# Bringing x and B to token rows by DMA transposes in place of TensorE transposes and VectorE copies

### Which function is being tuned?

```python
proj = u @ w_in                                    # u: 2048 tokens x 1024 a core
z, xbc, dt_raw, g_b, g_c, h = jnp.split(proj, SPLITS, axis=-1)
xbc, new_ssd_conv = causal_dwconv(xbc, st_ssd_conv, ssd_conv_w, ssd_conv_b)   # 4 taps over tokens
xbc = jax.nn.silu(xbc)
xs, bs, cs = jnp.split(xbc, [D_SSD, D_SSD + SSD_GROUPS * SSD_STATE], axis=-1)  # 1024, 256, 256 features
...
xd = (x * dt[..., None])
states = jnp.einsum('bcsgn,bcsgr,bcsgrp->bcgrpn', bc, decay_s, xd)             # sums over tokens: x and B by token rows
```

### What does the change do?

SyncE issues a DMA transpose for each of the ten tiles once its silu is done, and counts their landing on `d_xT`. TensorE's transposes and VectorE's copies of these tiles are gone. The first tap of tile m waits for the landing of tile m - 3 in place of the end of its transposes on TensorE, and SyncE waits for all ten before the gate. SyncE's four small stores of the stage keep their order among themselves and now stand between the transposes.

```diff
@@ sync_program @@
-    for q in range(3):
-        e.wait_ge(s.a_p2b, p2_place_sx(q) + 1)
-        e.dma_start(out=d.xbc_s[:, 2, q * 512:(q + 1) * 512], in_=b.p2sx[:]).then_inc(s.d_p2sx, 16)
+    e.wait_ge(s.v_p1n, NT)
+    e.wait_ge(s.p_p1T, NT)
+    for m in range(11):
+        if m < 10:
+            src = b.p2acc[m % 3][:].bitcast(BF16)[:, 0:T] if m < 8 else b.BT[:, m - 8, :]
+            out = b.x_tok[:, :, m * 128:(m + 1) * 128] if m < 8 else b.B_tok[:, :, (m - 8) * 128:(m - 7) * 128]
+            e.wait_ge(s.a_p2sil, m + 1)
+            e.dma_start_transpose(out=out, in_=src).then_inc(s.d_xT, 16)
+        if m in (2, 6, 10):
+            q = m // 4
+            e.wait_ge(s.a_p2b, p2_place_sx(q) + 1)
+            e.dma_start(out=d.xbc_s[:, 2, q * 512:(q + 1) * 512], in_=b.p2sx[:]).then_inc(s.d_p2sx, 16)
     e.wait_ge(s.a_p2b, p2_place_xl() + 1)
     e.dma_start(out=d.xbc_p.rearrange("r (m p) -> (r m) p", m=12), in_=b.xclT[:]).then_inc(s.d_p2sx, 16)
+    e.wait_ge(s.d_xT, 16 * 10)
     gate(e, s, 1)
@@ tensor_program @@
-    def xbc_to_tokens(m):
-        pv = ps.p2T[:].bitcast(BF16)
-        src = b.p2acc[m % 3][:].bitcast(BF16)[:, 0:T] if m < 8 else b.BT[:, m - 8, :]
-        e.wait_ge(s.a_p2sil, m + 1)
-        if m >= 1:
-            e.wait_ge(s.v_p2T, m)
-        for c in range(NCH):
-            last = e.transpose(pv[:, c * 128:(c + 1) * 128], src[:, c * 128:(c + 1) * 128], b.ident_b[:])
-        last.then_inc(s.p_p2T, 1)
...
-        if 0 <= it - 3 < 10:
-            xbc_to_tokens(it - 3)
@@ scalar_program, first_tap @@
         if 3 <= m < 11:
-            e.wait_ge(s.p_p2T, m - 2)
+            e.wait_ge(s.d_xT, 16 * (m - 2))
@@ vector_program @@
-    def xbc_to_tokens(m):
-        e.wait_ge(s.p_p2T, m + 1)
-        out = b.x_tok[:, :, m * 128:(m + 1) * 128] if m < 8 else b.B_tok[:, :, (m - 8) * 128:(m - 7) * 128]
-        e.tensor_copy(out, ps.p2T[:].bitcast(BF16).rearrange("p (c f) -> p c f", c=NCH)).then_inc(s.v_p2T, 1)
...
-        if 0 <= it - 3 < 10:
-            xbc_to_tokens(it - 3)
```

More of the change, by code:

```diff
@@ L334, in __init__ @@
         self.l_p2z, self.a_p2tap, self.v_p2acc, self.a_p2sil = sem("l_p2z"), sem("a_p2tap"), sem("v_p2acc"), sem("a_p2sil")
-        self.p_p2T, self.v_p2T = sem("p_p2T"), sem("v_p2T")
+        self.d_xT = sem("d_xT")
         self.v_p2s, self.a_xsT, self.d_p2sx = sem("v_p2s"), sem("a_xsT"), sem("d_p2sx")
```

### Where does the old version spend its time?

The page is one execution under the profiler, slowest core; times in us unless marked ns, Lnnn a source line. Parts: engine busy times, 40 slices in busy tenths (PEclk is TensorE's granted clock), DMA queues, the critical chain, the costliest instruction groups (busy, mean ns, idle before and its releaser), DMA issues.

```text
span 1157.6 us, 19115 instructions; the slowest of 8 cores (1151.3 to 1157.6 us)
## 1 busy us (share of the span) xinstructions
PE 1035.6 (89%) x6210; PEld 498.5 (43%) x6210; DVE 738.0 (64%) x881; ACT 605.1 (52%) x1116; POOL 180.2 (16%) x278
## 2 busy tenths in 40 slices
PE   3679968798887879799899889999999999999997
PEld 1345533343443434344344344444444444444443
DVE  3669996778696968664899555555555556322222
ACT  4649864665757666642667255555555555211111
POOL 3420100212212121210233211111111110000000
PEclk9789988989898989899999899999999999999999
DMA  8534400101112121166898523333333331233331
GB/s 233 149 55 75 66 2 2 29 2 30 20 32 46 38 46 20 46 119 197 279 322 295 152 67 60 58 59 60 58 56 56 56 55 28 98 111 109 115 116 46
DMA packets 38535, 100.28 MB, mean 87 GB/s; under 512 B 5959, under 2 KB 7991, under 8 KB 38407
## 3 DMA queue, kind: packets, MB, share of 16 engines
q1 hardware_dynamic: 22455, 68.09, 18.2%
q0 software_dynamic: 15984, 30.97, 16.5%
HBM read 103.47 MB, written 26.99 MB: 113 GB/s over the span
## 4 chain that ended last, share of the span: by engine, by line
PE 75%; DVE 7%; ACT 7%; issue 5%; DMA 3%; POOL 2%; SPq 0%; ACTq 0%; DVEq 0%; POOLq 0%
PE Fb L879 3%; PE Fa L879 3%; PE Fe L879 3%; PE Fd L879 3%; PE Fh L879 3%; PE Fc L879 3%; PE Ff L879 3%; PE Fg L879 3%; PE Rc L879 3%; PE Ra L879 3%; PE Rd L879 3%; PE Rb L879 2%; PE Fg L1267 2%; PE Fb L1267 2%; PE p4ba L1174 2%
## 5 line engine op out<-in xcount | busy, mean ns | idle before, releaser
L1671 DVE SCALAR_TENSOR_TENSOR p5acca<-p5rawa,c_cwf,p5acca 128x512 f32<-128x512 f32 x60 | 45.1, 752 | 44.4 <-ACT p5acca L1290 41.3
L1671 DVE SCALAR_TENSOR_TENSOR p5accc<-p5rawc,c_cwf,p5accc 128x512 f32<-128x512 f32 x58 | 43.6, 751 | 42.3 <-ACT p5accc L1290 38.9
L1671 DVE SCALAR_TENSOR_TENSOR p5accb<-p5rawb,c_cwf,p5accb 128x512 f32<-128x512 f32 x58 | 43.6, 751 | 40.7 <-ACT p5accb L1290 37.7
L1029 PE MATMUL SG<-Rhi,lst_b 128*128 128x512 bf16 x64 | 21.5, 421 | 36.0 <-ACT Mbb L1290 19.9
L1290 ACT ACT_TABLE_LOAD x35 | 44.9, 1283 | 16.6 <-DMA p1xa<-xp 6.5
L742 POOL TENSOR_SCALAR rs<-ss 128x2 f32<-128x2 f32 (+1 forms) x17 | 7.0, 414 | 278.8 <-ACT yn L1290 278.7
L1290 ACT ACTIVATE p6ja<-p6ya 128x1024 bf16<-128x1024 f32 (+1 forms) x9 | 9.5, 1056 | 72.2 <-DVE p6ya L1668 72.2
L1290 ACT ACTIVATE p6jb<-p6yb 128x1024 bf16<-128x1024 f32 x8 | 8.5, 1056 | 66.8 <-DVE p6yb L1668 66.8
L797 POOL TENSOR_TENSOR hT<-hT,dec_all 128x1024 f32<-128x1024 f32 x15 | 31.8, 2123 | 27.7 <-ACT hTb L1290 27.7
L1290 ACT ACTIVATE yn<-t 128x512 bf16<-128x512 f32 x32 | 19.8, 621 | 30.2 <-DVE t L1665 30.2
L1671 DVE SCALAR_TENSOR_TENSOR p2accc<-p2rawc,c_cwx,p2accc 128x2048 f32<-128x2048 f32 x12 | 28.2, 2348 | 9.9 <-ACT p2accc L1290 9.1
(11 more groups left out here) (770 smaller groups left out, 2747.2 us busy)
## 6 DMA issues: line engine op xcount, KB each, us to landing
wd<-w_down_t POOLq DMA_DIRECT2D x22, 256.0 KB, 5.4
ssm_s<-oba SPq DMA_DIRECT2D x8, 512.0 KB, 5.7
ssm_s<-obb SPq DMA_DIRECT2D x8, 512.0 KB, 5.3
y_p<-p6oa SPq DMA_DIRECT2D x8, 512.0 KB, 2.9
y_p<-p6ob SPq DMA_DIRECT2D x8, 512.0 KB, 2.9
wo_fa<-w_out_t SPq DMA_DIRECT2D x6, 512.0 KB, 3.8
p4xa<-xp SPq DMA_DIRECT2D x6, 512.0 KB, 6.4
x_d<-p4ya SPq DMA_DIRECT2D x6, 512.0 KB, 4.9
```

The source lines that it names most:

```text
L1029: last = e.matmul(ps.SG[:, q * 512:(q + 1) * 512], lhsT=b.lst_b[:], rhs=b.Rhi[:, at:at + 512], start=True, stop=True)
L1671: e.scalar_tensor_tensor(out=out, in0=in0, scalar=scalar, in1=in1, op0=ALU.mult, op1=op1).then_inc(sem, 1)
```

### How long did it take before?

| | |
|---|---|
| time, median of 3 | 1157.71 us |
| span of the profiled execution, slowest core | 1157.6 us (cores 1151.3 to 1157.6) |
| PE busy | 1035.6 us (89%) |
| DVE busy | 738.0 us (64%) |
| ACT busy | 605.1 us (52%) |
| POOL busy | 180.2 us (16%) |
| front stage, tiles 2 to 11 | from about 77 to 178 us of the span |

### Faster or slower?

New time over old: 1.010, so slower.

The kernel takes 1169.07 us after the change (median of 4, 1167.31 to 1172.16) against 1157.78 us before (median of 4): ratio 1.010, 95% interval 1.0082 to 1.0118, slower by 11.3 us. In some executions of these kernels one die is granted only 0.84 to 0.87 of TensorE's clock and the time is over 100 us longer; times and ratios here are of the other executions.

A forecast was written before the change was run, and what follows sets the result against it. VectorE bounded the front stage before; the new ScalarE loop adds eight transpose landings of D each, changing it by 8D - 37.7 us. With D = 9 us that is 34 us slower; expected 1190 us, range 1152 to 1256.

The forecast's parts named there:

- VectorE set the pace: Front stage: VectorE runs three taps in 7.25 us and a 1.13 us copy per tile, without idle time.
- at most 11.3 us could be won: Front stage: the change takes ten copies off VectorE, which caps the gain at 11.3 us.
- One round: ScalarE's front-stage loop: a transpose's landing time, then first tap and silu, 2.09 plus 1.90 us.
- 8D - 37.7 us: Predicted shift in the start of the front stage's closing operations: eight transpose landing times less 37.7 us.
- the sum: Front stage: eight landings, seven first-tap and silu pairs, one 1.28 us table load, then closing taps, against 174.04 before.
- D = 9 us: Estimated landing time of one DMA transpose beside weight loads, giving 34 us slower, near 1192 us.
- break-even of 4.7: Landing time per transpose, 4.7 us, at which the front stage would neither gain nor lose.
- The upper bound of the range: Slowest whole-kernel time expected, 1256 us, from a transpose landing time of 17 us.
- D = 17: Landing time of 17 us per front-stage transpose, which would give 1256 us.
- The other side: Front-stage transposes land in 2.9 to 3.5 us, loop stays under VectorE's 7.25 us: about 1148 us; faster 0.19.
- TensorE's lost transposes: Front stage: TensorE loses ten groups of transposes, but it runs ahead of VectorE there.

### Why the forecast had the right side and the wrong size

The main cause: the transposes made a series out of ScalarE's work. A first tap cannot start before the transpose of the tile three before it has landed, and the silu that releases the next transpose stands behind that first tap. On the slowest core VectorE idled 22.5 us for such first taps where it had spent 11.3 us on copies. With the same transposes reading from other tiles, so that no first tap waits for a landing, the kernel took 1150.95 us against 1158.98 for the kernel before: the whole loss, and a gain of 0.7% beside it, hangs on that wait. (The stage here is the stretch from VectorE's taps of tile 2 to its closing sums.)

- **VectorE set the pace, and at most 11.3 us could be won.** Right. Without the wait the stage fell from 87.9 to 78.5 us, 9.4 of those 11.3; most of the rest is idle time of 1.35 to 2.6 us a core before taps that wait for ScalarE's other work.
- **One round costs the landing time D plus 2.09 and 1.90 us, and the stage changes by 8D - 37.7 us.** Right in form. The eight distances from silu to first tap on the slowest core have a mean of 6.1 us: 8 * 6.1 - 37.7 = 11.1 us, against 11.9 in its stage and 11.3 in the timed kernel. Small terms were left out, a second table load of 1.28 us among them: with the weight loads beside the transposes taken away, and landings of 4.5 us in the mean, the stage measured 88.4 us where the sum gives 86.
- **D = 9 us, about twice the middle of the plain transfers' 2.9 to 6.9.** This is the step that failed. It was an estimate from rows of other transfers (twice their middle would even be 9.8), and it was half as large again as the 6.1 measured. Each microsecond of it weighs eightfold: 34 us slower by the sum, 11.3 measured. It gave every landing a price near that of the worst. With no weight loads in flight a transpose of 128x2048 lands in 4.2 to 4.4 us in the median and 5.4 at most, about the break-even of 4.7; beside them three of the eight took 7.4 to 9.9 us on the slowest core. Taking the loads away brought the stage from 97.1 back to 88.4 us, against 87.9 before the change. The upper bound of the range rested on D = 17, for which no row stood and which no x tile reached: the longest took 13.5 us, in the run with silu put ahead of the first tap. So the series turns an expected gain of 9 to 11 us into nothing, and the contention turns nothing into the loss.
- **The other side, D = 2.9 to 3.5 us for 1148 us.** It did not come: no transpose landed under 4.2 us. The time it named was nearly reached by another way, 1150.95 us with the wait on the buffer gone and landings of 6.6 us in the mean, so it was the wait and not the speed of the transposes that stood before it.
- **TensorE's lost transposes give nothing, as it runs ahead of VectorE.** Right: TensorE was busy 7.9 us less in the changed kernel and the stage grew; with no first tap waiting for a landing, VectorE's taps stood back to back from tile 5 on in the slowest core, so TensorE did not hold them up. The transposes' own traffic was not the cause either: with all ten of them in place the stage was then at its shortest.

A rule by which the time would have been far off: the Trainium skill (VectorE: DVE Perf Modes, The three transpose paths) gives 1309 ns for one 128x128 block through the DMA crossbar. Sixteen blocks landed here in 4.3 us, 0.27 us a block, so the figure must not be multiplied by the number of blocks.

Not foreseen: the output projection stage got shorter on all cores, from 141.5 to 136.7 us in the mean. From 530 to 670 us the granted clock was 0.96 to 0.99 by core before and 0.99 to 1.00 after, which could be worth up to 4 us of the 140 by an estimate from the means (0.970 and 0.998). The row loads there land in 6.2 us before and 6.1 after, as the mean of the cores' medians, which tells nothing. In the changed kernel with the silu put ahead of the first tap, the cores that came early had 135 to 137 us and the late ones 140 to 144, which would fit cores that meet less in their loads. Neither is shown: no run isolates the clock or the loads, and the cause stays open. The shorter stage is why the mean span grew by 4.6 us while the front stage grew by 9.2.

### What carries over to other kernels?

Before moving a step from a fast engine to a DMA, follow its completion to what waits for it: if the waiter stands ahead of the instruction that releases the next transfer, every landing is paid in full, and a microsecond of landing time counts once a tile. Break the series first, by a buffer that the waiter does not overwrite; here that turned 1.0% slower into 0.7% faster. And size a landing from the stretch where it will run: the same transfer took 4.3 us in a quiet stretch, up to three times that beside a few weight loads, and up to 24 us beside nine loads issued together. A load put off to clear one stretch can so hold up the gate behind the next.

### What did the hardware show?

- A DMA transpose of 128x2048 bf16 within SBUF, issued by SyncE, lands in 4.2 to 4.4 us in the median with no weight load beside it, in about 2,080 packets of some 250 B. Of the plain transfers of 512 KB, all between SBUF and tensors outside it, the quickest group landed in 2.9 us before and 3.4 after, and most took longer than the transpose (up to 11.7 us in the median). The Trainium skill (Advanced Engine Details and Errata, X-Bar Transpose (TRN2)) says that transpose DMAs are as fast as regular ones; these landing times neither bear that out nor refute it, since no run has a plain transfer on the same path in the same stretch.
- Beside nine weight loads issued together (four of 512 KB, five of 256 KB) the same transpose landed in 21.0 to 24.1 us on the eight cores, and the one behind it in 6.8 to 7.8.
- The issue itself takes SyncE 1.7 to 2.2 us per transpose in a quiet stretch, and more beside weight loads or close behind another transpose, up to 8.2 us in the changed kernels and 18 us beside the nine loads. These rows are of core 4 in the kernel with the silu put first:

```profile
108.80 1.70 SPq L595 DMA_TRANSPOSE x_tok<-p2accc  x1
...
133.58 8.15 SPq L595 DMA_TRANSPOSE x_tok<-p2accc  x1
141.82 3.76 SPq L595 DMA_TRANSPOSE x_tok<-p2acca  x1
```
